# The first third of the modulation product: scaled pieces summed on GpSimd, and one product of the sum

## The edit

The eight pieces are now loaded during the projection, two in each of its rounds 1 to 3 and one in rounds 4 and 5, each to a place of its own. ScalarE multiplies each piece in place with its column of silu(c) (`ada_scale`, between the chunks' `act_hi`), GpSimd adds seven of them to the first (`ada_first`, in blocks of 512 columns), and TensorE multiplies the sum once with a matrix of ones (`ada_row`), behind the last level. The 32-column copies (`crep`) are no longer made, and the loads of the output projection wait for the sum instead of for the product.

```diff
--- before.py
+++ after.py
@@ -119,7 +119,7 @@
                            ("og_rms", 1), ("ec_ready", 1), ("h2tok", 4),
                            ("e21_ready", 1), ("xs_out", 8), ("last_root", 1), ("fin_ss", 2), ("fin_rms", 2),
                            ("fin_sc", 2))),
-                ("dve_a", (("x_lo", 8), ("lbd_ready", 1), ("csil_ready", 1), ("crep_ready", 8), ("f_ready", 4),
+                ("dve_a", (("x_lo", 8), ("lbd_ready", 1), ("csil_ready", 1), ("f_ready", 4),
                            ("q_ready", 1), ("k_ready", 4), ("hgate_ready", 4), ("z_out", 8),
                            ("sx_ready", 8), ("hg_mul", 2), ("mix_out", 4),
                            ("h1_ready", 4), ("ffn_col", 1), ("q_col", 3), ("y_tok", 1), ("h2_ready", 8),
@@ -701,9 +701,11 @@
         ada_w = d["w_ada_2"][0].rearrange("(k p) n -> p k n", p=P)
         ADA_B = 6 * D // CH
         ADA_GROUPS = [(b, k) for b in range(ADA_B) for k in range(KT)]
-        ADA_SLOT = (2, 3, 4, 5, 10, 11, 0, 1)
         ADA_FIRST = KT
-        ADA_LEVELS = (0, 1, 2, 4, 5, 7)
+        ADA_PLACE = [slot[11], slot[2], slot[3], slot[4], slot[5], slot[10], mixin[:, :],
+                     R24[:, 2 * CH:3 * CH]]
+        ADA_ROUND = (1, 1, 2, 3, 4, 5, 2, 3)
+        ADA_SUMS = (0, 1, 2, 6, 3, 7, 4, 5)
         ADA_BANK = (6, 2, 3)
         ADA_REST = [(b, k) for k in range(KT) for b in range(1, ADA_B)]
         ada_raw = [projR[:, 2 * CH:3 * CH], slot[5]]
@@ -713,12 +715,6 @@
         XT_BANKS = (2, 3, 5, 6)
         PROJ1_ORDER = (0, 1, 2, 3, 6, 4, 5)
 
-        def ada_slot(g):
-            return ADA_SLOT[g]
-
-        def ada_round(g):
-            return ADA_SLOT[:g + 1].count(ADA_SLOT[g])
-
         @block.sync
         def _(sp):
             sp.dma_start(x_tok.rearrange("p (t n) -> p t n", t=TT),
@@ -726,9 +722,8 @@
 
             def ada_load(g):
                 b, k = ADA_GROUPS[g]
-                sp.dma_start(slot[ada_slot(g)],
-                             ada_w[:, k, b * CH:(b + 1) * CH]
-                             ).then_inc(sem(f"ada_full{ada_slot(g)}"), 16)
+                sp.dma_start(ADA_PLACE[g], ada_w[:, k, b * CH:(b + 1) * CH]
+                             ).then_inc(sem(f"ada_full{g}"), 16)
 
             for j in range(2):
                 sp_load(sp, proj1, 0, j)
@@ -741,14 +736,18 @@
                 for j in range(2):
                     sp.wait_ge(*upto(f"proj1_lo{j}", i * 2))
                     sp_load(sp, proj1, PROJ1_ORDER[i], j)
-                ada_load(i - 1)
+                for g in range(ADA_FIRST):
+                    if ADA_ROUND[g] == i:
+                        if g == 6:
+                            sp.wait_ge(*upto("n1_ss"))
+                        if g == 7:
+                            sp.wait_ge(*upto("xT_done", 4))
+                            sp.wait_ge(*upto("n1_sq", TT))
+                        ada_load(g)
             for j in range(2):
                 sp.wait_ge(*upto(f"proj1_lo{j}", IN1 // 512 * 2))
-            for g in range(6, ADA_FIRST):
-                ada_load(g)
-            sp.wait_ge(*upto("ada_done", 2))
+            sp.wait_ge(*upto("ada_first", 4 * (KT - 1)))
             sp_first(sp, wout1)
-            sp.wait_ge(*upto("ada_done", KT))
 
             def ada_rest(m):
                 b, k = ADA_REST[m]
@@ -964,8 +963,21 @@
                                compare_op=ALU.not_equal, fill=1.0, base=0, pattern=[[-1, P]],
                                channel_multiplier=1).then_inc(sem("c1"), 1)
 
+
+            def ada_first(g):
+                at = ADA_SUMS.index(g)
+                pool.wait_ge(*upto("ada_scaled", at + 1))
+                for c in range(0, CH, 512):
+                    if at > 1:
+                        pool.wait_ge(*upto("ada_first", 4 * (at - 2) + c // 512 + 1))
+                    total, raw = ADA_PLACE[0][:, c:c + 512], ADA_PLACE[g][:, c:c + 512]
+                    pool.tensor_tensor(total, raw, total, ALU.add).then_inc(sem("ada_first"), 1)
+
+            for g in ADA_SUMS[1:-1]:
+                ada_first(g)
             pool.wait_ge(*upto("q_ready"))
             pool.memset(S4[:, :], 0.0).then_inc(sem("lv_zero"), 1)
+            ada_first(ADA_SUMS[-1])
 
             pool.wait_ge(*upto("vtok_done", 2 * TT))
             pool.memset(wrb[:, :], 0.0).then_inc(sem("bd_zero"), 1)
@@ -1138,6 +1150,13 @@
             act.wait_ge(*upto("vec_ready", 2))
             act.activation(small[:, 16:24], vec[:, VO["c_2"]:VO["c_2"] + KT], ACT.Sigmoid
                            ).then_inc(sem("csig_ready"), 1)
+            def ada_scale(*pieces):
+                for g in pieces:
+                    act.wait_ge(*upto("csil_ready"))
+                    act.wait_ge(*upto(f"ada_full{g}", 16))
+                    act.activation(ADA_PLACE[g], ADA_PLACE[g], ACT.Copy, scale=csil[:, g:g + 1]
+                                   ).then_inc(sem("ada_scaled"), 1)
+
             def proj1_seen(n):
                 for j in range(2):
                     act.wait_ge(*upto(f"proj1_out{j}", n))
@@ -1149,19 +1168,26 @@
                                    ).then_inc(sem("vtok_ready"), 1)
 
             proj1_hi(2)
+            ada_scale(0, 1)
             proj1_hi(3)
+            ada_scale(2)
             proj1_seen(2)
             act.activation(T4[:, :], tile(projR, 4, 4), ACT.Sigmoid).then_inc(sem("hg_sig"), 1)
             act.activation(S4[:, :], tile(projR, 0, 4), ACT.Sigmoid).then_inc(sem("hg_sig"), 1)
+            ada_scale(6)
             proj1_hi(4)
+            ada_scale(3)
             act.wait_ge(*upto("f_ready", 4))
             act.activation(tile(projR, 4, 4), tile(projR, 4, 4), ACT.Sigmoid, scale=-1.0
                            ).then_inc(sem("hg_sig"), 1)
+            ada_scale(7)
             proj1_hi(5)
+            ada_scale(4)
             proj1_seen(4)
             act.activation(G4[:, :], tile(projR, 12, 4), ACT.Sigmoid).then_inc(sem("hg_sig"), 1)
             v_tokens(0, V4)
             proj1_hi(6)
+            ada_scale(5)
             v_tokens(1, SV4)
 
             lam = vec[:, VO["lru_lambda_2"]:VO["lru_lambda_2"] + HT]
@@ -1213,7 +1239,7 @@
                 elif li < 4:
                     soft(li + 2)
 
-            act.wait_ge(*upto("ada_done", KT))
+            act.wait_ge(*upto("ada_done"))
             act.activation(mod_row(0), bank[ADA_BANK[0]][:, :], ACT.Copy).then_inc(sem("ada_row"), 1)
 
             act_first(act, wout1)
@@ -1597,14 +1623,13 @@
                 mm.then_inc(sem("xT_done"), 1)
             unread(6)
 
-            def ada(g):
-
-                b, k = ADA_GROUPS[g]
-                pe.wait_ge(*upto(f"ada_full{ada_slot(g)}", 16 * ada_round(g)))
+            def ada_row():
+
+                pe.wait_ge(*upto("ada_first", 4 * (KT - 1)))
                 for j in range(4):
-                    mm = pe.matmul(bank[ADA_BANK[b]][32 * j:32 * j + 32, :], crep[:, k * 32:(k + 1) * 32],
-                                   slot[ada_slot(g)][:, j * 512:(j + 1) * 512],
-                                   start=(k == 0), stop=(k == KT - 1), skip_group_check=True)
+                    mm = pe.matmul(bank[ADA_BANK[0]][32 * j:32 * j + 32, :], ones[:, 0:32],
+                                   ADA_PLACE[0][:, j * 512:(j + 1) * 512], start=True, stop=True,
+                                   skip_group_check=True)
                 mm.then_inc(sem("ada_done"), 1)
 
             def proj1_chunk(r, j):
@@ -1655,9 +1680,7 @@
             for j in range(2):
                 proj1_chunk(6, j)
 
-            pe.wait_ge(*upto("crep_ready", KT))
             pe.wait_ge(*upto("pT_ready"))
-            ada(0)
             pe.wait_ge(*upto("proj1_out0", IN1 // 512))
             pe.wait_ge(*upto("proj1_out1", IN1 // 512))
             pe.wait_ge(*upto("vtok_ready", 2 * TT))
@@ -1671,7 +1694,6 @@
                 pe.matmul(bank[h % 4][:, 256:384], k[:, P:T], q[:, P:T], start=True, stop=True
                           ).then_inc(sem("z_done"), 1)
 
-            ada(1)
             pe.wait_ge(*upto("z_out", SB_HEADS))
             pe.wait_ge(*upto("k_ready", 4))
             pe.wait_ge(*upto("q_ready"))
@@ -1697,8 +1719,8 @@
                                        level_q(li)[:, h * T + qt * P:h * T + (qt + 1) * P],
                                        start=True, stop=True)
                 mm.then_inc(sem("lv_done"), 1)
-                if li in ADA_LEVELS:
-                    ada(2 + ADA_LEVELS.index(li))
+                if li == len(LEVELS):
+                    ada_row()
 
             def mod(b):
                 pe.wait_ge(*upto("ada_row", b + 1))
@@ -2264,11 +2286,6 @@
             dve.wait_ge(*upto("csig_ready"))
             dve.tensor_tensor(csil[:, :], small[:, 16:24], vec[:, VO["c_2"]:VO["c_2"] + KT], ALU.mult
                               ).then_inc(sem("csil_ready"), 1)
-            dve.wait_ge(*upto("csil_ready"))
-            dve.wait_ge(*upto("ones_set"))
-            for k in range(KT):
```

(2 more changed lines are left out.)

## The program it belongs to

```python
# first block
proj = rmsnorm(x, attn_pre_norm) @ w_in            # 1024 x 3584
hq, hf, hi, hg, sq, sk, sv = jnp.split(proj, splits, axis=-1)
...
# second block
mod = jax.nn.silu(c) @ w_ada[l] + b_ada[l]         # 1 x 1024 @ 1024 x 6144
sh1, sc1, gt1, sh2, sc2, gt2 = [m[:, None, :] for m in jnp.split(mod, 6, axis=-1)]
h = rms_norm(x, g_mix[l]) * (1 + sc1) + sh1
```

## The kernel as it stood

| what | us |
|---|---|
| median of 3 runs (lowest, highest) | 945.34 (943.08, 945.34) |
| span of the profiled execution | 939.6 |
| projection, 26 to 96 us: TensorE / VectorE / ScalarE / GpSimd busy, of 70.0 | 70.00 / 39.75 / 29.97 / 2.74 |
| levels, 102 to 128 us: the same, of 26.0 | 24.57 / 21.34 / 19.21 / 0.00 |
| whole span: TensorE / VectorE / ScalarE / GpSimd busy | 786.0 / 471.9 / 338.1 / 54.8 |

### Profiler output for the unedited kernel

How to read it: one execution, slowest core, us unless ns; L and a number is a source line. 1 busy time by engine, 2 the same in 40 slices (tenths; PEclk the granted TensorE clock), 3 DMA queues, 4 the chain that set the end, 5 groups by cost and what they waited for, 6 DMA issues and landing times.

```text
span 939.6 us, 20123 instructions
## 1 busy us (share of the span) xinstructions
PE 786.0 (84%) x7481; PEld 600.4 (64%) x7482; DVE 471.9 (50%) x818; ACT 338.1 (36%) x509; POOL 54.8 (6%) x145
## 2 busy tenths in 40 slices
PE   8999999899999999999999997975575566776554
PEld 7999789678888887979989754543232333343222
DVE  4664787757786853776895633341221212232123
ACT  7443666453543436655873411211010101010112
POOL 4000000000000000020130000000000000000000
PEclk9999999999999999999999998998887979898797
DMA  7876332648989745562447979999999999999995
GB/s 236 290 277 220 111 107 75 224 147 317 342 298 333 264 151 205 160 216 91 136 152 284 424 270 420 420 422 421 422 423 421 423 420 422 423 421 423 421 423 214
DMA packets 97523, 278.78 MB, mean 297 GB/s; under 512 B 9375, under 2 KB 69194, under 8 KB 80074
## 3 DMA queue, kind: packets, MB, share of 16 engines
q1 hardware_dynamic: 97194, 277.95, 77.2%
q10 hardware_dynamic: 288, 0.27, 0.1%
HBM read 277.15 MB, written 1.05 MB: 296 GB/s over the span
## 4 chain that ended last, share of the span: by engine, by line
PE 57%; DMA 14%; SPq 12%; DVE 8%; ACT 5%; issue 4%; DVEq 0%; ACTq 0%; POOL 0%; POOLq 0%
SPq L861 10%; PE bank L2170 8%; DMA Whi<-in_w_up 6%; PE bank L385 5%; PE bank L387 5%; PE bank L386 5%; PE bank L2192 4%; PE bank L1808 4%; PE bank L1810 4%; PE bank L1809 4%; DMA projR<-in_w_up 3%; DMA Wlo<-in_w_up 3%; DMA Wlo<-in_w_gate_up 2%; DVE Whi_r L327 1%; PE acc L1834 1%
## 5 line engine op out<-in xcount | busy, mean ns | idle before, releaser
L385 PE MATMUL bank<-R_r,Whi_r 128*128 128x256 f32 x448 | 128.9, 288 | 3.0 <-DVE Whi_r L2233 2.6
L386 PE MATMUL bank<-R_r,Whi_r 128*128 128x256 f32 x448 | 126.9, 283 | 0.0
L3023 DVE TENSOR_TENSOR V<-V,bank 64x256 f32<-64x256 f32 x34 | 14.4, 424 | 216.0 <-ACT V L1530 216.0
L387 PE MATMUL bank<-R_r,Whi_r 128*128 128x256 f32 x368 | 104.3, 283 | 0.0
L385 PEld LDWEIGHTS bank<-R_r,Whi_r 128*128 128x128 f32 x448 | 86.0, 192 | 6.4 <-DVE Whi_r L2233 3.2
L1530 ACT ACTIVATE V<-bank 64x256 f32<-64x256 f32 x34 | 12.8, 375 | 204.7 <-PE bank L2170 204.7
L386 PEld LDWEIGHTS bank<-R_r,Whi_r 128*128 128x128 f32 x448 | 86.0, 192 | 0.1
L2170 PE MATMUL bank<-Whi,S 128*32 128x256 f32 x832 | 59.4, 450 | 30.9 <-DMA Whi<-in_w_up 30.6
L318 ACT ACTIVATE Whi_r<-Wlo 128x1024 fp32r<-128x1024 f32 x62 | 62.1, 1051 | 56.2 <-PE bank L387 53.7
L2170 PE MATMUL bank<-w_gate,S 128*32 128x256 f32 x352 | 52.2, 461 | 33.9 <-DMA projR<-in_w_up 33.9
L327 DVE TENSOR_TENSOR Whi_r<-Wlo,Whi_r 128x1024 fp32r<-128x1024 f32 x48 | 58.0, 1250 | 31.6 <-ACT Whi_r L318 31.6
(11 more groups left out here) (520 smaller groups left out, 1601.3 us busy)
## 6 DMA issues: line engine op xcount, KB each, us to landing
Wlo<-in_w_down SPq DMA_DIRECT2D x29, 1024.0 KB, 20.4
Wlo<-in_w_in SPq DMA_DIRECT2D x24, 1024.0 KB, 5.3
Wlo<-in_w_gate_up SPq DMA_DIRECT2D x22, 1024.0 KB, 7.7
Whi<-in_w_down SPq DMA_DIRECT2D x20, 1024.0 KB, 25.3
R<-in_w_down SPq DMA_DIRECT2D x18, 1024.0 KB, 25.4
Wlo<-in_w_ada SPq DMA_DIRECT2D x14, 1024.0 KB, 9.1
Whi<-in_w_gate SPq DMA_DIRECT2D x10, 1280.0 KB, 24.2
Whi<-in_w_up SPq DMA_DIRECT2D x10, 1280.0 KB, 26.9
```

The lines of the kernel that those rows point to most:

```text
L385: pe.matmul(o, w_hi[:, c], tile(x_hi, k), start=start, stop=False, skip_group_check=True)
L386: pe.matmul(o, w_hi[:, c], tile(x_lo, k), start=False, stop=False, skip_group_check=True)
L387: return pe.matmul(o, w_lo[:, c], tile(x_hi, k), start=False, stop=(k == KT - 1), skip_group_check=True)
```

## A guess before measuring

TensorE was taken to limit the projection, with 1.7 us slack for VectorE, and VectorE the later levels once products left. A 1.4 us gain and 1.5 us loss sum to 0.1 us: 945.5 us, 8 in 10 between 942.5 and 949.

## Measured

About level: a run takes 0.49% more time than it did.

| | us |
|---|---|
| before, median of 7 (lowest, highest) | 944.57 (943.08, 945.34) |
| after, median of 7 (lowest, highest) | 948.46 (947.27, 950.76) |
| ratio after / before, 95% interval | 1.0049 [1.0036, 1.0062] |

The account below looks back on a forecast made before the run.

Parts of the forecast that it names:

- What TensorE has less to do is worth 1.4 us: In the levels, seven of eight 1.0 us products leave TensorE; only part sets the end, moving the chain forward about 1.4 us.
- VectorE's own work per level: From the fourth level on, with TensorE's period one product shorter, VectorE's own work of some 2.3 us per level limits.
- The late ScalarE costs 0.4 us: In the projection, two scalings of 2.0 us exceed 1.86 us idle; that chunk starts 2.1 us late, 0.4 beyond the slack.
- The additions cost some 1.1 us beyond the late ScalarE: In the projection, GpSimd's additions lengthen VectorE's subtractions, 1.2 us, beyond the slack in two late chunks; total loss 1.5, 0 to 5.
- The way to the slower side that I named, 949 us: GpSimd's additions stall VectorE in every chunk from 44 to 90 us and early loads come late: 0.6 us in eight chunks.
- the doubled loads: In the projection's early rounds, the doubled loads come late; named as part of the way to 949 us.

## Afterwards

### Why the prediction was wrong

The main cause: GpSimd's additions hold up VectorE's instructions in the first projection, whose weights come in chunks that VectorE prepares for TensorE. VectorE was 1.7 us ahead of TensorE there, and that margin was used up. The same additions, put into the kernel before with nothing else, made it slower by 7.0 us (951.47 beside 944.47 us, ratio 1.0086 [1.0064, 1.0109]); the change without them, with its sum on TensorE, took as long as the kernel before (ratio 0.9991 [0.9971, 1.0012]). The changed kernel is slower by less, because a gain of 1.6 us behind the projection stands against a loss of 7.2 us in it: at the first load of the down projection's weights it is 5.65 us late. By the medians it is 3.9 us slower. Its ratio, 1.0049 [1.0036, 1.0062], stands for 3.4 to 5.9 us, which holds the 5.65; whether some of it is won back later is not shown.

- **What TensorE has less to do is worth 1.4 us: right, with one size off.** The prediction said that of the seven products taken off TensorE, only about 1.4 us lie on the chain, as VectorE and ScalarE limit the early levels of HGRN2. From the last result of the projection to the last collection of the levels it took 27.96 us before and 26.33 after, 1.6 less. With the seven products cut short and nothing else changed it was 26.49, 1.5 less. VectorE's own work per level, which I had put at 2.3 us, was 2.0 in the last two (2.98 us per level less waits of 0.94 and 1.02).
- **The late ScalarE costs 0.4 us: the mechanism is right, and it is small.** Two scalings of 2.0 us stand before a chunk with 1.86 us of idle time. ScalarE did begin that chunk late, at 57.2 us instead of 55.4. With the sum moved to TensorE and the scalings kept, TensorE waited 0.21 us there; with the scalings cut to one column and the additions kept, the projection ended at 104.60 us instead of 104.66.
- **The additions cost some 1.1 us beyond the late ScalarE, so that the projection loses 1.5 us in all: this step failed.** The projection lost 7.2 us. The 1.5 was put down and not added up from terms. I had taken the price from a later place of the trace, where a pair of VectorE's subtractions takes 3.55 us instead of 2.36 beside GpSimd, and laid it on the subtractions only. The additions also ran for 45.1 us in all, not for some 35. Two things were missing.
  - VectorE has more work on SBUF between the chunks: three sets of four products by a column of numbers, and one product of 1024 columns. Each instruction waits for about one addition, however short it is. The sets of four took 4.4, 4.7 and 5.0 us instead of 1.4, 1.1 and 1.7, the single one 2.3 instead of 1.2, and the pair of subtractions behind them up to 4.5. Before the critical chunk that is 3.05 + 1.1 + 2.2 = 6.3 us more work against a margin of 1.7 us. VectorE's busy time from 26 to 96 us went from 39.75 to 55.86 us. The count of instructions times the length of one addition was in reach: GpSimd's products of 512 columns with two inputs, which that kernel has later on, took 1.3 to 1.4 us each, and up to 2.1 us.
  - An idle TensorE pays twice. It waited 0.73 and 4.24 us for VectorE, and after the second wait its granted clock was 0.55 for 3.8 us, nearly all at 1.2 GHz instead of 2.4, which cost another 1.6 us. The two waits and the slow stretch are 6.6 of the 7.2 us.
- **The way to the slower side that I named, 949 us, was nearly the outcome, but not its mechanism.** It spread the loss evenly, 0.6 us in each of eight chunks, and gave the doubled loads a part. Most of the loss is one chunk. The loads have hardly a part: with only the additions cut away, the projection ended at 98.1 us, and before at 97.5.

That VectorE and GpSimd share a way into SBUF is in the Trainium skill, page "SBUF — State Buffer", section "Who interferes with whom": a VectorE instruction with two SBUF inputs contends with a GpSimd instruction that reads SBUF, one with at most one SBUF input and outside the two-port modes does not, and the loser waits for the whole instruction. The traces agree on which instructions suffer: the product of two SBUF tiles went from 1.22 to 2.31 us, while the one that takes its large operand from PSUM stayed at 0.68 us. They agree on the length of the wait inside the projection too: with the additions in blocks of 128 columns instead of 512, four products by a column took 1.9 us instead of 4.4. These products read one SBUF tile and a column or two of numbers; whether they ran in a two-port mode no run here shows. The traces do not agree on the length of the wait everywhere: behind the projection of that same run one VectorE instruction stood still for 5.5 us, while 13 additions went past.

The Trainium skill, page "TensorE: Matmul & The Clock Gate", section "Part 1: The HAM clock gate (the "warmup" mystery)", has 1.2 GHz as the clock of an idle array that has just been given work; the granted clock of 0.55 behind the 4.24 us wait agrees.

### What to carry to other kernels

GpSimd is not a free engine where TensorE follows close behind VectorE: list all of VectorE's instructions in the stretch whose operands are all in SBUF, short ones too, and price each at the length of one GpSimd instruction before laying the sum against the margin. Smaller GpSimd instructions shorten each wait, but the whole takes longer (65.1 us instead of 45.1 here) and may block VectorE somewhere else. When gains and losses come out at zero, add to the bad side what TensorE loses at the lower clock behind a long wait: here 1.6 us behind 4.24 us.

### What the runs showed that I had not expected

- With the additions in 112 blocks of 128 columns (0.41 us each while VectorE stood still), one VectorE instruction of 1.21 us took 6.76 us and ended 1.1 us after the last of the 16 additions that ran beside it; it was not let in between them. In the projection of the same run VectorE got in between, and there the additions were slowed instead: 32 of them took 22.6 us. What decides who is let in was not found out.
- Cutting the additions into smaller blocks thus moved the loss: the projection ended at 98.55 us instead of 104.66, the levels at 130.46 instead of 130.99, and the kernel took 947.87 us, 1.0037 [1.0026, 1.0049] of before.
- Leaving out part of the modulation vector went with a kernel that was 9 to 35 us shorter and had fewer TensorE instructions, since the choice of experts follows from it. Such a run is read at marks ahead of that choice, or the work is left whole.
